# First K|V on ScalarE's queue, Q of the first two k in two transfers, squares of x behind later splits

**Profiler page.** The page is one execution under the profiler, slowest core; times in us unless marked ns, Lnnn a source line. Parts: engine busy times, 40 slices in busy tenths (PEclk is TensorE's granted clock), DMA queues, the critical chain, the costliest instruction groups (busy, mean ns, idle before and its releaser), DMA issues.

```text
span 126.9 us, 2760 instructions; the slowest of 8 cores (125.2 to 126.9 us)
## 1 busy us (share of the span) xinstructions
PE 117.7 (93%) x832; PEld 110.5 (87%) x832; DVE 94.9 (75%) x181; ACT 80.2 (63%) x172; POOL 19.6 (15%) x33
## 2 busy tenths in 40 slices
PE   4976999999999999999999999999999999999920
PEld 4955888899999999999999999999998988888910
DVE  1333799940799969998997989999879999950560
ACT  4145998734999259949778779998856536202440
POOL 3000000025000000240007028252610010000110
PEclk9999999999999999999999999999999999999997
DMA  2699989899999997945189281473800000000044
GB/s 69 142 189 303 250 231 303 268 260 316 323 311 337 333 222 262 363 187 168 36 218 325 92 285 50 141 231 124 305 31 3 3 0 0 0 5 0 0 165 168
DMA packets 13199, 22.27 MB, mean 176 GB/s; under 512 B 1520, under 2 KB 8816, under 8 KB 13184
## 3 DMA queue, kind: packets, MB, share of 16 engines
q1 hardware_dynamic: 12896, 21.89, 56.7%
q10 hardware_dynamic: 288, 0.20, 0.5%
HBM read 21.04 MB, written 1.05 MB: 174 GB/s over the span
## 4 chain that ended last, share of the span: by engine, by line
PE 86%; DMA 6%; SPq 2%; ACT 1%; issue 1%; POOLq 0%; DVE 0%; ACTq 0%; DVEq 0%
PE ps_proj L1132 45%; PE ps_s L1221 9%; PE ps_s L1097 8%; DMA w_raw<-in_w_items 6%; PE ps_t L1221 4%; PE ps_t L1090 4%; PE ps_s L1191 3%; PE ps_o L1214 3%; PE ps_r L1221 2%; PE ps_o L1221 2%; PE ps_o L1090 2%; PE ps_t L1202 1%; PE ps_r L1154 1%; SPq L341 1%; PE ps_s L1179 1%
## 5 line engine op out<-in xcount | busy, mean ns | idle before, releaser
L1132 PE MATMUL ps_proj<-x_hi,w_split 128*128 128x256 f32 (+1 forms) x320 | 59.8, 284 | 0.0
L1132 PEld LDWEIGHTS ps_proj<-x_hi,w_split 128*128 128x128 f32 x320 | 50.3, 190 | 0.2
L1132 PE MATMUL ps_proj<-x_lo,w_split 128*128 128x256 f32 (+1 forms) x160 | 45.2, 282 | 0.0
L697 DVE TENSOR_TENSOR w_split<-w_raw,w_split 128x1024 fp32r<-128x1024 f32 x28 | 33.6, 1222 | 3.4 <-ACT w_split L444 3.4
L444 ACT ACTIVATE w_split<-w_raw 128x1024 fp32r<-128x1024 f32 x28 | 29.1, 1066 | 4.0 <-PE ps_r L1221 2.0
L1132 PEld LDWEIGHTS ps_proj<-x_lo,w_split 128*128 128x128 f32 x160 | 30.4, 190 | 0.1
L1097 PE MATMUL ps_s<-w_split,x_hi 128*128 128x512 f32 x32 | 10.2, 400 | 1.5 <-ACT w_split L436 1.5
L390 POOL TENSOR_TENSOR x<-x,r_all 128x256 f32<-128x256 f32 x4 | 3.8, 950 | 37.3 <-DVE x L797 37.3
L1221 PE MATMUL ps_s<-w_split,mix_hi 128*128 128x512 f32 x32 | 9.2, 393 | 0.0
L692 DVE TENSOR_TENSOR w_split<-w_raw,w_split 128x512 fp32r<-128x512 f32 x8 | 5.5, 691 | 4.0 <-ACT w_split L436 3.9
L436 ACT ACTIVATE w_split<-w_raw 128x512 fp32r<-128x512 f32 x8 | 5.1, 632 | 4.9 <-DMA w_raw<-in_w_items 4.8
(11 more groups left out here) (143 smaller groups left out, 212.1 us busy)
## 6 DMA issues: line engine op xcount, KB each, us to landing
w_raw<-in_w_items SPq DMA_DIRECT2D x28, 512.0 KB, 6.6
w_raw<-in_w_items SPq DMA_DIRECT2D x8, 256.0 KB, 6.7
x<-in_x_t SPq DMA_DIRECT2D x8, 192.0 KB, 6.1
w_raw<-in_w_items SPq DMA_DIRECT2D x8, 128.0 KB, 5.8
h<-in_x_own SPq DMA_DIRECT2D x1, 1024.0 KB, 8.6
x<-in_g_final SPq DMA_DIRECT2D x1, 512.0 KB, 6.3
out<-h SPq DMA_DIRECT2D x2, 256.0 KB, 2.1
out<-h SPq DMA_DIRECT2D x1, 320.0 KB, 2.5
```

Source lines behind the costliest of these rows:

```text
L697: dve.tensor_tensor(w_split[:, split_slot(j), 1], w_raw[:, j % RAW], w_split[:, split_slot(j), 0].bitcast(F32), ALU.subtract).then_inc(w_l ...
L1132: mm = pe.matmul(bank(j), w_split[:, split_slot(j), w, k * P:(k + 1) * P], (x_hi, x_lo)[v][:, k, W - n:], start=k == 0 and i == 0, stop=k ...
```

**Timings so far.**

- median of 3 runs: 130.3 us (128.21, 130.3, 132.38)
- profiled execution: 128.4 us, span of its slowest core 126.9 us (cores 125.2 to 126.9)
- TensorE matmuls: 117.7 us, 93% of the span
- VectorE: 94.9 us, 75%
- ScalarE: 80.2 us, 63%
- granted TensorE clock, mean of each core: 0.988 to 0.996

**Task.**

```python
def rms_norm(x, g):
    xf = x.astype(jnp.float32)
    y = xf * lax.rsqrt(jnp.mean(xf * xf, axis=-1, keepdims=True) + EPS)
    return (y * g.astype(jnp.float32)).astype(x.dtype)

def reference(x, norm_g, w_in, sinks, conv_w, w_out, final_g):   # x is (1, 2048, 1024) f32
    B, S, _ = x.shape
    pos = jnp.arange(S, dtype=jnp.int32)
    h = x
    for _ in range(DEPTH):                                       # DEPTH = 1
        xn = rms_norm(h, norm_g)
        proj = jnp.einsum('bsd,de->bse', xn, w_in)
        offs = list(np.cumsum(IN_SPLITS)[:-1])                   # q 512, k 128, v 128, then 5 x 512
        q, k, v, g_attn, b_gate, c_gate, h_in, g_conv = jnp.split(proj, offs, axis=-1)
        q = partial_rope(q.reshape(B, S, N_Q_HEADS, HEAD_DIM), pos)
        k = partial_rope(k.reshape(B, S, N_KV_HEADS, HEAD_DIM), pos)
        v = v.reshape(B, S, N_KV_HEADS, HEAD_DIM)
        attn = sliding_window_sink_attention(q, k, v, sinks)     # window 128
        y_attn = attn * jax.nn.silu(g_attn)
        y_conv = b_gate * causal_short_conv(c_gate * h_in, conv_w)
        y_conv = y_conv * jax.nn.silu(g_conv)
        mix = jnp.concatenate([y_attn, y_conv], axis=-1)
        h = h + jnp.einsum('bse,ed->bsd', mix, w_out)
    return rms_norm(h, final_g)
```

**Modification.** The transfer of K|V of k = 0 is issued by ScalarE, ahead of g_in, and no longer by SyncE. Q of k = 0 and k = 1 comes in two transfers of 256 columns, each with its own semaphore, its own high and low split and its own products; for k = 0 to 2 the products of Q are grouped by piece. `square_x(0)` moves from behind `split_feed(1)` to behind `split_feed(3)`, and `square_x(2)` and `add_squares(2)` swap places with `split_feed(5)`, so that they come behind it.

```diff
--- before.py
+++ after.py
@@ -95,6 +95,8 @@
 WARM_UP = 13
 
 KV_FIRST = 3
+
+HALF_Q = 2
 
 TH = 4
 STEPS_CONV = CONV_K
@@ -205,6 +207,7 @@
         x_in = [sem(f"x_in{k}") for k in range(KT)]
         kv_in = [sem(f"kv_in{k}") for k in range(KT)]
         q_in = [sem(f"q_in{k}") for k in range(KT)]
+        q_in_second = [sem(f"q_in_second{k}") for k in range(HALF_Q)]
         w_in_sbuf = [sem(f"w_in_sbuf{i}") for i in range(RAW)]
         g_in_in = sem("g_in_in")
         consts_in = sem("consts_in")
@@ -293,6 +296,16 @@
 
             return (kv_hi_done, k) if k else (first_kv_hi, 1)
 
+        def q_pieces(k):
+
+            if k < HALF_Q:
+                return (0, QC // 2, q_in[k]), (QC // 2, QC, q_in_second[k])
+            return (0, QC, q_in[k]),
+
+        def q_count(k):
+
+            return k + 1 + min(k + 1, HALF_Q)
+
         def split_slot(j):
             return (j - FEED // 2) % SPLIT
 
@@ -332,17 +345,20 @@
                 elif slot < FEED:
 
                     k = min(KT - 1, ((slot + 1) * D_MODEL - 1) // FC)
-                    sp.wait_ge(q_lo_done, k + 1)
+                    sp.wait_ge(q_lo_done, q_count(k))
                     sp.wait_ge(kv_lo_done, k + 1)
                 sp.dma_start(w_raw[:, slot], w_items[j]).then_inc(w_in_sbuf[slot], 16)
 
             for k in range(KT):
                 rows = slice(k * P, (k + 1) * P)
                 sp.dma_start(x[:, k], x_t[:, k]).then_inc(x_in[k], 16)
-                sp.dma_start(feed_raw[:, k, QC:].rearrange("p (j c) -> p j c", c=P),
-                             w_items[4:6, :, rows].rearrange("j p c -> p j c")).then_inc(kv_in[k], 16)
-                sp.dma_start(feed_raw[:, k, 0:QC].rearrange("p (j c) -> p j c", c=P),
-                             w_items[0:4, :, rows].rearrange("j p c -> p j c")).then_inc(q_in[k], 16)
+                if k:
+
+                    sp.dma_start(feed_raw[:, k, QC:].rearrange("p (j c) -> p j c", c=P),
+                                 w_items[4:6, :, rows].rearrange("j p c -> p j c")).then_inc(kv_in[k], 16)
+                for c0, c1, landed in q_pieces(k):
+                    sp.dma_start(feed_raw[:, k, c0:c1].rearrange("p (j c) -> p j c", c=P),
+                                 w_items[c0 // P:c1 // P, :, rows].rearrange("j p c -> p j c")).then_inc(landed, 16)
             for j in range(FEED, N):
                 load_w(j)
                 if j == ROPE_AFTER:
@@ -432,8 +448,10 @@
                 if k:
                     act.wait_ge(kv_in[k], 16)
                     act.activation(feed_split[:, k % RING, 0, QC:], feed_raw[:, k, QC:], ACT.Copy).then_inc(kv_hi_done, 1)
-                act.wait_ge(q_in[k], 16)
-                act.activation(feed_split[:, k % RING, 0, 0:QC], feed_raw[:, k, 0:QC], ACT.Copy).then_inc(q_hi_done, 1)
+                for c0, c1, landed in q_pieces(k):
+                    act.wait_ge(landed, 16)
+                    act.activation(feed_split[:, k % RING, 0, c0:c1], feed_raw[:, k, c0:c1], ACT.Copy)\
+                        .then_inc(q_hi_done, 1)
 
             def split_w(j):
                 act.wait_ge(w_in_sbuf[j % RAW], 16 * ((j - FEED) // RAW + 1))
@@ -547,6 +565,8 @@
                 act.activation(mix_hi[:, tile], y[:, tile], ACT.Copy).then_inc(mix_hi_done, 1)
 
             def start():
+                act.dma_start(feed_raw[:, 0, QC:].rearrange("p (j c) -> p j c", c=P),
+                              w_items[4:6, :, 0:P].rearrange("j p c -> p j c")).then_inc(kv_in[0], 16)
                 act.dma_start(g_in[:, :], g_in_t).then_inc(g_in_in, 16)
                 act.wait_ge(zeroed, 1)
                 act.activation(ones[:, :], zeros[:, :], ACT.Exp)
@@ -568,13 +588,13 @@
             start()
             split_feed(0)
             split_feed(1)
-            square_x(0)
             split_feed(2)
             split_feed(3)
+            square_x(0)
             split_feed(4)
             square_x(1)
+            split_feed(5)
             square_x(2)
-            split_feed(5)
             split_feed(6)
             square_x(3)
             split_feed(7)
@@ -688,9 +708,12 @@
                                   feed_split[:, k % RING, 0, QC:].bitcast(F32), ALU.subtract).then_inc(kv_lo_done, 1)
                 if k == 0:
                     low_x()
-                dve.wait_ge(q_hi_done, k + 1)
-                dve.tensor_tensor(feed_split[:, k % RING, 1, 0:QC], feed_raw[:, k, 0:QC],
-                                  feed_split[:, k % RING, 0, 0:QC].bitcast(F32), ALU.subtract).then_inc(q_lo_done, 1)
+                pieces = q_pieces(k)
+                for i, (c0, c1, _) in enumerate(pieces):
+                    dve.wait_ge(q_hi_done, q_count(k) - len(pieces) + i + 1)
+                    dve.tensor_tensor(feed_split[:, k % RING, 1, c0:c1], feed_raw[:, k, c0:c1],
+                                      feed_split[:, k % RING, 0, c0:c1].bitcast(F32), ALU.subtract)\
+                        .then_inc(q_lo_done, 1)
 
             def split_w(j):
                 dve.wait_ge(w_hi, j - FEED + 1)
@@ -1092,10 +1115,11 @@
                                        skip_group_check=True)
                     return mm
 
-                def q(v, w, first=False):
+                def q(v, w, c0, c1):
                     for b in range(BLOCKS):
-                        mm = pe.matmul(q_bank[b], (x_hi, x_lo)[v][:, k, (1 + b) * P:(2 + b) * P], hl[:, w, 0:QC],
-                                       start=k == 0 and first, stop=last and w == 1)
+                        mm = pe.matmul(q_bank[b][:, c0:c1], (x_hi, x_lo)[v][:, k, (1 + b) * P:(2 + b) * P],
+                                       hl[:, w, c0:c1], start=k == 0 and v == 0 and w == 0 and c0 == 0,
+                                       stop=last and w == 1, skip_group_check=True)
                     return mm
 
                 pe.wait_ge(x_hi_done, k + 1)
@@ -1107,19 +1131,25 @@
                             ((0, 1, x_lo_done), (1, 0, kv_lo_done)):
                         pe.wait_ge(low, k + 1)
                         kv(v, w)
-                    pe.wait_ge(q_hi_done, k + 1)
-                    q(0, 0, True)
-                    q(1, 0)
+                    pieces = q_pieces(k)
+                    for i, (c0, c1, _) in enumerate(pieces):
+                        count = q_count(k) - len(pieces) + i + 1
+                        pe.wait_ge(q_hi_done, count)
+                        q(0, 0, c0, c1)
+                        q(1, 0, c0, c1)
+                        pe.wait_ge(q_lo_done, count)
+                        mm = q(0, 1, c0, c1)
                 else:
-                    pe.wait_ge(q_hi_done, k + 1)
-                    q(0, 0)
+                    pe.wait_ge(q_hi_done, q_count(k))
+                    q(0, 0, 0, QC)
                     pe.wait_ge(x_lo_done, k + 1)
                     kv(1, 0)
-                    q(1, 0)
+                    q(1, 0, 0, QC)
                     pe.wait_ge(kv_lo_done, k + 1)
                     kv(0, 1)
-                pe.wait_ge(q_lo_done, k + 1)
-                q(0, 1).then_inc(fed, 1)
+                    pe.wait_ge(q_lo_done, q_count(k))
+                    mm = q(0, 1, 0, QC)
+                mm.then_inc(fed, 1)
 
             def product(j, k0, k1):
                 if k0 == 0:
```

**After the run.** Change in run time: +1.1%.

The kernel became slower: 1.011 of the time before, 95% interval 1.0069 to 1.0151, about 1.4 us. The lowest time of the changed kernel is 129.56 us (127.81 us before), the profiled execution took 130.01 us (128.4 us before). Over all 23 executions of each kernel the median rose from 130.16 to 140.93 us, because in 15 of those of the changed kernel at least one pair of cores ran with a granted TensorE clock of about 0.82 for most of the span. The ratio is that of the executions near each kernel's fastest (within 1.5%); with every execution taken in whose cores all ran at full clock, 23 of the kernel before and 8 of the changed one, both means are 130.05 us, so the size of the loss hangs on this choice.

The account below looks back on a forecast made before the run. The prediction took TensorE to bound the kernel, with only 1.87 us of early idle time to win. It kept 0.9 us of that, 0.5 safe, and forecast 129.2 us, range 127.2 to 131.1 us.

Parts of the forecast that it names:

- TensorE's early waits for Q and K|V: Early in the feed: 0.89 us before Q of k = 0, 0.34 before K|V and 0.64 before Q of k = 1.
- g_in goes out 0.4 us later and is still in time: Start of the feed, ScalarE's queue: g_in issued 0.4 us later was claimed to land in time, at no cost.
- K|V leaves 0.43 us earlier, nothing is won: K|V of k = 0: issued 0.43 us earlier, but its products still start at 5.91 us behind the warm-up.
- The gain of the pieces of Q: Early feed: Q's first halves and later squares shorten TensorE's waits; 0.9 us of 1.87 kept, 0.5 of it safe.
- 0.8 less 0.7 plus 0.64 us: About 0.8 won at Q of k = 0, about 0.7 returned waiting for K|V, 0.64 won at Q of k = 1.
- the landings of Q of k = 3 and 4: Just before 15.21 and 16.85 us in the feed; Q of k = 3's product can move forward only some 0.5 us.
- The way to the other side: Two more transfers and their issues, 0.5 us each, delay landings of k = 2 and 3; TensorE waits; 131.5 us.

**Why the prediction was wrong.**

The prediction was 129.2 us against 130.3 us before, a gain. Measured was a loss of 1.1% (1.0069 to 1.0151). The size of that loss is less sure than its cause: the 8 executions with all cores at full clock took 129.56 to 131.19 us, seven of them inside the predicted range of 127.2 to 131.1 us, and their mean is 130.05 us, as is that of the 23 of the kernel before. What failed is the direction and the step behind it.

The main cause is the transfer of the first K|V on ScalarE's queue ahead of g_in: it makes g_in (4 KB, the weights of the norm) land late, the scaling of x waits for g_in, and TensorE's first products wait for the scaling. With that transfer put back on SyncE, and everything else of the change kept, the kernel took 0.997 (0.9936 to 1.0004) of the time before, against 1.011 with it (on another chip). With that transfer as the only change to the kernel before, the cores' mean span grew from 126.4 to 127.1 us on one chip, about half of the 1.1%. That g_in's lateness by itself costs was shown in the kernel before: with g_in issued 1.8 us later and nothing else moved, the time was 1.0179 (1.0129 to 1.0230).

**Where TensorE waits: right in the reading, not in what it was worth.** The prediction said that only TensorE's early waits for Q and K|V, 1.87 us on the slowest core, can be won. In the changed kernel that core has none of them left, but its first products start 1.38 us later, which hides them.

**"g_in goes out 0.4 us later and is still in time": the step that failed.** It took the landing as issue plus the old duration. g_in was issued 0.5 us later, but the scaling of x that waits for it started 1.8 us later in the mean of the cores (5.98 us instead of 4.20 us) and up to 7.33 us. The warm-up products end at about 6.1 us; the first real products started at 6.87 us in the mean and at 8.20 us on the latest core, before at 6.07 us at the latest. With g_in put ahead of K|V on ScalarE's queue, the scaling started at 4.74 us: about two thirds of the delay come from g_in's place behind K|V's 128 KB, and the later issue itself is 0.5 us of that.

**"K|V leaves 0.43 us earlier, nothing is won": the direction was missed.** K|V of k = 0 was first used at 5.25 us in the mean instead of 4.37 us, although it was issued earlier. SyncE's queue no longer sends K|V at 1.5 us but Q, so that Q, x and K|V are under way at once. That they take the DMA engines from each other is inferred from the later landing and was not isolated; issued by ScalarE behind g_in, at 1.49 us as before the change, K|V was first used at 5.49 us. The Trainium skill, "DMA: Bandwidth & Descriptors", section "Issuing engines are not separate DMA queues", says that transfers started by different engines run on the same 16 DMA engines and interleave, and that a second issuing engine saves only the time to issue. The trace agrees in so far as nothing but issue time was saved: 0.4 us at the issue, while the landing came 0.9 us later.

**What the late start cost.** The first products started 0.99 us later in the mean of the cores, the other projections behind the feed 0.46 us later, attention 0.60 us later: the feed took part of the delay back. On some cores a wait behind the warm-up also slowed what follows, for which the prediction had no term. On the core whose first products came at 8.20 us, behind a wait of 1.9 us, the granted clock was 0.50 (1.2 GHz) from 10 to 12 us, and on two others products ran 0.21 us apart instead of 0.12 us for 3 to 4 us; these three cores had the longest spans. With g_in delayed further and a wait of 3.3 us the clock was 0.50 to 0.53 from 8 to 14 us. How much is the wait and how much the slower products was not separated. On the slowest core of the changed kernel's profiled execution only 0.28 us of the delay were left where the other projections begin, and 1.2 us more arose in them, 0.5 us of it as a wait for VectorE; the source of the rest is open.

**The gain of the pieces of Q: too large.** 0.9 us was predicted for the pieces and the squares; the prediction's own terms, 0.8 less 0.7 plus 0.64 us, add up to 0.74 us, and its 129.2 us lies 1.1 us below the time before. With the first K|V on SyncE they gave 0.3% (the interval goes from nothing to 0.64%), about 0.4 us; the pieces alone 0.2% with an interval that includes none. The waits before Q of k = 0 and 1 did go, but on the slowest core with the first K|V on SyncE TensorE waited 1.3 us before K|V of k = 2 and Q of k = 2 and 3 instead, and from its first products to the other projections it needed 23.20 us in the mean of the cores, before 23.23 us. The prediction named the landings of Q of k = 3 and 4 as a limit and still kept more than that limit's 0.5 us in its sum.

**The way to the other side that was named was not the one.** The prediction feared later landings of k = 2 and 3 by two more transfers (131.5 us). On the slowest core of the changed kernel the products of k = 1 to 3 had no wait, and with the first K|V back on SyncE and the additional transfers kept there was no loss; the loss came from the first landings.

**What to carry to other kernels.**

A small transfer that the first computation waits for should be the first on its queue, and its landing can't be had by adding an issue delay to the old duration: here 0.5 us later at the issue became 1.8 us at the user, and 1.8 us became 3.6 us. Moving the first K|V to a second issuing engine saved 0.4 us at the issue and lost 0.9 us at the landing, so look in the trace whether the issue or the landing sets its user, and look at every core: one core's trace showed the late start, but not that some cores had none and others twice as much. Where a warm-up keeps TensorE busy until data arrive, data that come after its end cost the wait and, on some cores here, then a stretch at half speed. And a wait that is removed can come back at the next landing: compare the time of the whole stage, not the waits that were aimed at.

**What the runs showed of the hardware.**

- The landing time of a 4 KB transfer depended on when it went out: issued at 1.06 us, with the queues still empty, it landed in about 3.1 us; issued at 2.85 us, with x, K|V and Q under way, it took 5.05 us.
- ScalarE issues a transfer that stands behind an activation in program order without waiting for it: it went out at 1.34 us, during the table load of 1.28 us that started at 1.28 us. With a wait for the activation's semaphore in between it went out at 2.85 us.
- With the granted clock shown as 1.00, products of 256 columns still ran 0.21 us apart on core 0 of the changed kernel from 7.85 to 10.2 us, and 0.12 us apart afterwards. So the spacing of the products has to be read beside the clock row.
- The granted clock has a third value. With 16 warm-up products it fell from 1.00 to 0.81 between 11 and 14 us on all cores of the profiled execution, after TensorE had been busy with few breaks, stayed there to the end, and the kernel took 1.0893 of the time before. It also occurs without them, in 15 of 23 executions of the changed kernel. The Trainium skill, "TensorE: Matmul & The Clock Gate", section "Seeing it yourself", names a peak-current limiter that takes the clock to 13/16 (1.95 GHz), which is 0.8125; the value agrees. The page has it take the whole die; the measurement, which decides, shows it on pairs of cores: in one execution cores 0 and 1 had a mean clock of 0.82 and 0.83, cores 2 and 3 of the same die 0.97 and 0.99. Why three more warm-up products make it so frequent was not settled.
